# The first layer's modulation slabs moved later, the second weight slab split in halves, and GpSimd's gain writes after the scaling

### Which lines change?

Modulation slabs 0 to 13 of the stream stand behind main slabs 9 to 27 (9, 10, 11, 13, 14, 15, 17, 18, 20, 21, 22, 24, 25, 27) instead of 4 to 22 (4, 5, 6, 8, 9, 10, 12, 13, 15, 16, 17, 19, 20, 22). All 14 are still summed. Slab 1 is rounded and split in two halves, and TensorE waits for the second half only at its third step of the slab. GpSimd waits for both halves of the second tile to be scaled before it starts a gain write in three places.

```diff
-    plan = [(14, 4, 22), (11, nets[0][0] + 4, nets[0][0] + 24), (8, nets[0][1] + 4, nets[1][0] - 2),
+    plan = [(14, 9, 27), (11, nets[0][0] + 4, nets[0][0] + 24), (8, nets[0][1] + 4, nets[1][0] - 2),
...
-                    yield from pe.wait_ge(rest, n)
+                    yield from pe.wait_ge(rest, (1, "a") if n == 1 else n)
...
                 for k in range(kcs):
+                    if n == 1 and k == kcs // 2:
+                        yield from pe.wait_ge(rest, n)
                     for signal, key in ready(k0 + k, t):
...
+            for i, kind, m in act.items(1):
+                yield from act_round(1, 1, slice(0, SLAB // 2), (1, "a"))
+                yield from act_round(1, 1, slice(SLAB // 2, SLAB))
             yield from act_split(AHEAD)
...
+            for i, kind, m in dve.items(1):
+                yield from dve_rest(1, 1, slice(0, SLAB // 2), (1, "a"))
+                yield from dve_rest(1, 1, slice(SLAB // 2, SLAB))
             yield from dve_split(AHEAD)
...
             yield from pool_post_norm(1)
+            yield from pool.wait_ge(scaled, (1, NT - 1, 1))
             yield from pool_gain(0, 1, 0)
             yield from pool_post_norm(2)
             yield from pool_post_norm(3)
+            yield from pool.wait_ge(scaled, (3, NT - 1, 1))
             yield from pool_gain(1, 0, 1)
...
             yield from pool_post_norm(4)
+            yield from pool.wait_ge(scaled, (4, NT - 1, 1))
             yield from pool_gain(1, 1, 2)
```

### What does the profiler show before the change?

The page is one execution under the profiler, slowest core; times in us unless marked ns, Lnnn a source line. Parts: engine busy times, 40 slices in busy tenths (PEclk is TensorE's granted clock), DMA queues, the critical chain, the costliest instruction groups (busy, mean ns, idle before and its releaser), DMA issues.

```text
span 961.2 us, 13438 instructions
## 1 busy us (share of the span) xinstructions
PE 953.2 (99%) x5418; PEld 827.7 (86%) x5418; DVE 740.0 (77%) x1145; ACT 544.8 (57%) x838; POOL 34.2 (4%) x58
## 2 busy tenths in 40 slices
PE   9999999999999999999999999999999999999997
PEld 7999989888888888888888888888888888888886
DVE  7799978788877767988678878766897678766563
ACT  6745553565455656665565454656776675454551
POOL 2000000020000001000000000001000100000000
PEclk9999999999999999999999999999999999999999
DMA  9877788498777753776467677763743266668511
GB/s 366 335 276 263 262 308 313 173 200 343 269 295 300 286 204 135 270 269 264 185 248 296 247 293 271 270 250 137 241 138 125 88 243 239 219 184 320 176 44 45
DMA packets 33151, 225.64 MB, mean 235 GB/s; under 512 B 4058, under 2 KB 4341, under 8 KB 6720
## 3 DMA queue, kind: packets, MB, share of 16 engines
q1 hardware_dynamic: 30960, 219.43, 61.8%
q0 software_dynamic: 1696, 5.08, 2.0%
q10 hardware_dynamic: 432, 0.26, 0.1%
HBM read 223.49 MB, written 1.26 MB: 234 GB/s over the span
## 4 chain that ended last, share of the span: by engine, by line
PE 93%; DVE 2%; DMA 2%; ACT 2%; SPq 0%; POOL 0%; issue 0%; DVEq 0%
PE psum L623 30%; PE psum L628 16%; PE psum L668 10%; PE psum L669 10%; PE psum L670 10%; PE psum L585 3%; PE psum L586 3%; PE psum L587 3%; DMA raw<-in_qk 2%; PE psum L888 2%; PE psum L740 1%; PE psum L739 1%; PE psum L741 1%; PE psum L320 1%; PE psum L956 1%; PE psum L601 0%
## 5 line engine op out<-in xcount | busy, mean ns | idle before, releaser
L512 DVE TENSOR_TENSOR low<-raw,high 128x2048 fp32r<-128x2048 f32 (+1 forms) x160 | 361.1, 2275 | 95.1 <-ACT high L506 95.0
L506 ACT ACTIVATE high<-raw 128x2048 fp32r<-128x2048 f32 (+1 forms) x160 | 299.9, 1897 | 15.1 <-DMA raw<-in_moba_qk 4.8
L623 PE MATMUL psum<-h_both,high 128*128 128x512 f32 x1272 | 305.3, 392 | 0.0
L623 PEld LDWEIGHTS psum<-h_both,high 128*128 128x128 f32 x1272 | 235.5, 188 | 48.2 <-issue 1.5
L628 PEld LDWEIGHTS psum<-h_both,low 128*128 128x128 f32 x1312 | 168.3, 191 | 6.4
L628 PE MATMUL psum<-h_both,low 128*128 128x256 f32 x1312 | 170.2, 283 | 0.0
L668 PE MATMUL psum<-high,y_hi 128*128 128x512 f32 x328 | 129.3, 394 | 0.0
L669 PE MATMUL psum<-low,y_hi 128*128 128x512 f32 x328 | 128.1, 391 | 0.0
L670 PE MATMUL psum<-high,y_lo 128*128 128x512 f32 x328 | 127.8, 390 | 0.0
L635 ACT ACTIVATE work_v<-psum 128x256 f32<-128x256 f32 x120 | 45.6, 383 | 142.2 <-PE psum L628 142.2
L521 DVE CUSTOM_DVE_ANT_0 raw<-raw,c_row 128x1024 f32<-128x1024 f32 x96 | 113.4, 1219 | 0.0
(11 more groups left out here) (195 smaller groups left out, 1033.6 us busy)
## 6 DMA issues: line engine op xcount, KB each, us to landing
raw<-in_gate_up SPq DMA_DIRECT2D x66, 1024.0 KB, 5.5
raw<-in_ada SPq DMA_DIRECT2D x48, 1024.0 KB, 4.9
raw<-in_down SPq DMA_DIRECT2D x33, 1024.0 KB, 4.9
raw<-in_mix SPq DMA_DIRECT2D x14, 1024.0 KB, 6.9
raw<-in_moba_qk SPq DMA_DIRECT2D x8, 1024.0 KB, 5.2
raw<-in_diff_qk SPq DMA_DIRECT2D x8, 1024.0 KB, 4.9
raw<-in_qk SPq DMA_DIRECT2D x4, 1024.0 KB, 16.2
raw<-in_branch SPq DMA_DIRECT2D x4, 1024.0 KB, 6.3
```

The source lines that it names most:

```text
L506: nc.scalar.activation(high[n % N_HI][:, s], raw[i % N_RAW][:, s], ACT.Copy).then_inc(*rounded.up(n if key is None else key))
L512: nc.vector.tensor_tensor(low[i % N_RAW][:, s], raw[i % N_RAW][:, s], high[n % N_HI][:, s].bitcast(F32), ALU.subtract).then_inc(*rest.up(key))
L623: nc.tensor.matmul(o[:, :], a, h_both[:, k, :, :], start=k == 0, stop=False)
```

### How fast was the old version?

| | us |
|---|---|
| median of three timed runs | 963.48 |
| profiled execution | 962.54 |
| its span | 961.2 |
| TensorE busy | 953.2 |
| VectorE busy | 740.0 |
| ScalarE busy | 544.8 |
| GpSimd busy | 34.2 |

### Did it help?

The edit cost 0.86% of the run time.

The changed kernel takes 971.04 us (median of six runs, 969.74 to 973.28); the kernel before took 962.87 in the six runs beside them. The ratio is 1.0086, with a 95% interval of 1.0071 to 1.0102: the change costs 8.2 us. The forecast was 971.4 in a range of 966.4 to 973.4, slower with a chance of 0.90. The profiled execution took 971.14 us, with a span of 969.8.

What follows compares the result with a forecast made beforehand. TensorE, busy for 99% of the span, was taken to bound the kernel. Terms -0.4 - 0.5 - 0.3 + 7.5 + 1.6 = +7.9 us on the 963.48 us median gave 971.4 us, range 966.4 to 973.4.

Steps and rivals of the forecast that it cites:

- Slab 1 in halves, and `ck`: TensorE's pauses before slab 1 (0.3 us) and at the forget gates' `ck` (0.42 us) go: gains 0.4 and 0.5 us.
- VectorE's delay: VectorE reaches the first output projection's norm chain 7.5 us late: 7.3 added work, 3.1 slip and waits, less 2.85 idle.
- loads in time: Rival: at the end of the first output projection only the added work counts; 966.8 us, or 968.4; chance 0.12.
- Hidden: Rival: VectorE's idle time takes in all three sums, TensorE turns on time, only gains stay; 962.3 us, chance 0.08.
- TensorE's pauses: VectorE's delay becomes TensorE's: 0.8 us at branch slab 23, 0.9 at the last merged quarter, 5.8 at the turn.
- The clock: Behind the pause at the first output projection's turn TensorE falls to half rate, costing 1.6 us.
- Clock kept: Rival: the norm chain is late but TensorE's clock does not fall behind the turn; 969.8 us, chance 0.26.
- Worse: Rival: half rate twice as long as at the start (973.0) or the further landing interval (973.9); chance 0.12.
- GpSimd's writes: At the post-norms of stages 1 and 3, later gain writes bring 8 transposes from 1.27 to 1.06 us: 0.3 gained.

Runs made afterwards that it cites:

- e1_plan_only: The kernel before with only the new positions of the modulation slabs, slab 1 whole and GpSimd's writes as before; 970.78 us, ratio 1.0082.
- e5_load_order: The changed kernel with modulation slab 11 behind main slab 25 instead of 24, so slab 25's load comes first; 970.04 us, ratio 1.0087.
- e2_no_plan: The changed kernel with the modulation slabs at their old positions, keeping slab 1 in halves and GpSimd's waits; 962.54 us, ratio 0.9994.
- e4_filled: The changed kernel with 28 small matmul calls ahead of the transposes at the first output projection's turn; 973.65 us, ratio 1.0105.
- e6_nine_to_22: The changed kernel with the 14 modulation slabs behind main slabs 9 to 22, one behind each; 963.48 us, ratio 1.0004.
- e8_nine_to_25: The changed kernel with the 14 modulation slabs behind main slabs 9 to 25 instead of 9 to 27; 966.6 us, ratio 1.0034.

### Why was the prediction right, and where not?

- **Slab 1 in halves, and `ck`** (-0.9 expected): -0.74 in the profiled execution. The mechanism held, the wait at `ck` went. The term carried no allowance for the late load of slab 3: in seven of the ten profiles with slab 1 in halves and the copy in its old place TensorE waits for that copy, for 0.2 to 1.4 us.
- **VectorE's delay** (7.5 us at the chain): 6.6. Step by step: added work 7.3 us as worked out; slab 24's rest ended at 152.75, as predicted; the first sum waited 0.44 us instead of 1.05 since its load was issued at 148.31 and not 149.03; slab 25's rest came at 157.67 instead of 158.33. Nearly all of the difference is that head start of the first load. The rival "loads in time" fell: both landing waits were there. "Hidden" fell at once.
- **TensorE's pauses** (0.8 + 0.9 + 5.8 = 7.5): measured 1.1 + 0.6 + 2.0 + 3.4 = 7.1. The sum held, the step that placed it did not. The prediction took the merge's last step and the turn as the only places behind slab 23 and passed over slab 27's own rest, which TensorE needs at 177.9. Its own numbers had it: merge until 177.4, 1.1 us to ScalarE's rounding, 2.3 of work, so 180.8. The 5.8 us were two pauses, 2.0 and 3.4. That mattered for the clock's term: the pause on which it rested was not of nearly 6 us but of 3.4.
- **The clock** (+1.6): 2.57 in the profiled execution, 1.0 too little. It fell, as forecast, but the low rate lasted 6.8 us instead of the 3.2 of the earlier trace rows, of which TensorE worked through some 5.5. Behind the same pause of 3.3 us it lasted 3.4 us and cost 1.6 in the profiles of `e1_plan_only` and `e5_load_order`, so the size held in two profiles of three, and which length an execution gets no row explains. It held by luck in part: it had been reasoned from a pause of nearly 6 us. The filled pause showed that the low rate comes from standing still. "Clock kept", which had 0.26, fell. "Worse", half rate for twice as long as at the start, described this execution well; its 973.0 was not reached since TensorE stood still for part of the low rate and did not lose by it there.
- **GpSimd's writes** (-0.3): the transposes near 389 and 677 us take 1.06 and 1.07 us as predicted. 0.4 us of the shift went between 197 us and the end, of which this is the part that has a row. Another 0.35 us moved from one stage's turn to another's: before it stood at 668.22, after at 379.37, both waiting for L369. Why was not settled.

In the profiled execution the change cost 8.6 us of span where 7.9 were worked out, most of the gap being the clock's 1.0 less the pauses' 0.4. That the median came within 0.4 us of the forecast is in part luck: the misses have opposite signs, and the kernel before ran at 962.87 beside it and not at 963.48.

### What carries over to other kernels?

Work that is moved to fill a busy engine's idle time has to be set against that engine's next deadline in every stage that it passes, and the engine waited for must be followed to each of its consumers, not to the last one only. A stall of a few microseconds on TensorE is to be priced with the half-rate stretch that may follow it, and that price differed between profiles of nearly equal kernels (1.6 and 2.6 us behind the same 3.3 us), so one profile does not settle it. Before trusting a gain of half a microsecond, look in several profiles at what a late load reaches: here it came out at two places in turn, and only a version that cleared both was measurably faster.

### What did the runs show of the hardware?

- A pause of 3.4 us behind steady work was followed by a granted clock of 0.50 in all three profiles that have it unfilled: for 6.8 us from 190.4 on, while TensorE still stood, in the changed kernel; for 3.4 us from 193.9, 1.2 us behind the restart, in `e1_plan_only`; for 3.4 us from 192.2, 0.4 us behind it, in `e5_load_order`. The Trainium skill (TensorE: Matmul & The Clock Gate, Part 1) has the low rate as the state of an engine that has not been busy of late. The two filled pauses agree, with 1.00 throughout.
- Waits of 1.0 to 1.2 us at the turn left the clock at 1.00 in three kernels, and a wait of 1.7 us for `ck` did in `e2_no_plan`. Near 25 us a wait of 1.3 to 1.4 us was followed by 3.4 us at half rate in two profiles (`e4_filled`, `e6_nine_to_22`; clock 0.83 from 24 to 34 us) and by none in a third (`e8_nine_to_25`, 1.00). What decides between them no row shows.
- The load of slab 3, issued in the same place in every kernel, was ready for ScalarE between 18.9 and 21.9 us.
- A matmul call in plain float32 is two matmuls in the trace, 0.11 us apart at 128 columns.
